# The second layer norm of a transformer block: one pass moved from VectorE to ScalarE and GpSimd, and the order of its steps changed

### What is the reference?

```python
def layer_norm(x, g, b):
    xf = x.astype(jnp.float32)
    mu = jnp.mean(xf, axis=-1, keepdims=True)
    var = jnp.mean(jnp.square(xf - mu), axis=-1, keepdims=True)
    y = (xf - mu) * lax.rsqrt(var + LN_EPS)
    return (y * g.astype(jnp.float32) + b.astype(jnp.float32)).astype(x.dtype)
...
        x = layer_norm(ALPHA * x + mod[:, 2] * mix, ln1_g[l], ln1_b[l])
        ff = squared_relu_mlp(modulate(x, mod[:, 3], mod[:, 4]), w_ff1[l], w_ff2[l])
        x = layer_norm(ALPHA * x + mod[:, 5] * ff, ln2_g[l], ln2_b[l])
```

### Which lines change?

Three things change in the last pass, for tiles 0 to 6. `mean2` and `squares` of a tile stand ahead of the take and the partial sum of the next tile's block 0, instead of behind them, and `finish2` behind the take of block 0 instead of block 1. The second pass of `finish2` is no longer done on VectorE: ScalarE multiplies the row by the reciprocal root (`rescale`, in place), and GpSimd adds the row b in place (`tensor_tensor`, two operands from SBUF). The store of the tile waits for GpSimd. The last tile is finished as before.

```diff
@@ -240,6 +240,7 @@
         v_a2, v_h2, v_xc, v_x1 = sig("v_a2"), sig("v_h2"), sig("v_xc"), sig("v_x1")
         v_sq, v_tmp, v_xf = sig("v_sq"), sig("v_tmp"), sig("v_xf")
         v_sum, v_mean, v_var2, v_rs2, v_xc2, v_y = sig("v_sum"), sig("v_mean"), sig("v_var2"), sig("v_rs2"), sig("v_xc2"), sig("v_y")
+        s_y, p_y = sig("s_y"), sig("p_y")


         WQ = [("ada", 4, 0), ("ada", 0, 1), ("win", 2, 2), ("ada", 5, 3), ("ada", 1, 0), ("ada", 6, 1), ("ada", 2, 3),
@@ -399,7 +400,7 @@
             e.dma_start(out=LN2B, in_=ln2_b.partition_broadcast(128).rearrange("p o (a b) -> p (o a) b", b=256)).then_inc(*d_ln2.up(1))
             for t in range(NT):
                 for h, (c0, c1) in enumerate(((0, 2048),) if t < NT - 1 else ((0, 1024), (1024, 2048))):
-                    e.wait_ge(*v_y.at(t, h))
+                    e.wait_ge(*(p_y.at(t) if t < NT - 1 else v_y.at(t, h)))
                     e.dma_start(out=y[t * 128:(t + 1) * 128, c0:c1], in_=X[:, t, c0:c1]).then_inc(*d_out.up(t, h))
             e.wait_ge(*d_out.at(NT - 1, 1))

@@ -447,6 +448,13 @@
                     e.wait_ge(*t_ff1.at(63, 0))
                     e.dma_start(out=WC, in_=w_ff2[15].rearrange("p (k n) -> p k n", k=16)).then_inc(*d_wc.up(0))
                 load_w(kind, i)
+
+
+            e.wait_ge(*d_ln2.at(1))
+            for t in range(NT - 1):
+                e.wait_ge(*s_y.at(t))
+                xs = X[:, t, :].rearrange("p (a b) -> p a b", b=256)
+                e.tensor_tensor(out=xs, in0=xs, in1=LN2B, op=ALU.add).then_inc(*p_y.up(t))


         def tensor_program(te):
@@ -1068,15 +1076,22 @@
                 s.wait_ge(*v_var2.at(t))
                 act(MV[t][:, 3:4], MV[t][:, 2:3], AF.Sqrt).then_inc(*s_rt2.up(t))

+            def rescale(t):
+                s.wait_ge(*v_rs2.at(t))
+                s.wait_ge(*v_xc2.at(t, 0))
+                act(X[:, t, :], X[:, t, :], AF.Identity, scale=MV[t][:, 4:5]).then_inc(*s_y.up(t))
+
             mean, fin = None, None
             for n, t in LAST:
+                if mean is not None:
+                    squares(mean)
                 if t < NT - 1:
                     part_sum(t, n)
                 if fin is not None:
-                    root2(fin)
+                    rescale(fin)
                     fin = None
                 if mean is not None:
-                    squares(mean)
+                    root2(mean)
                     mean, fin = None, mean
                 if n == 2 and t < NT - 1:
                     mean = t
@@ -1484,6 +1499,8 @@
                     if h == 0:
                         v.wait_ge(*s_rt2.at(t))
                         v.reciprocal(out=mv[:, 4:5], in_=mv[:, 3:4]).then_inc(*v_rs2.up(t))
+                    if t < NT - 1:
+                        continue
                     v.wait_ge(*v_xc2.at(t, h))
                     v.wait_ge(*v_rs2.at(t))
                     stt(xs, xs, mv[:, 4:5], LN2B[:, 2 * c0:2 * c1, :], ALU.mult, ALU.add).then_inc(*v_y.up(t, h))
@@ -1502,18 +1519,17 @@
                         v.wait_ge(*v_x1.at(NT - 1))
                     for n, t in ff2_order(p):
                         ff2_take(p, n, t)
-            mean, fin = None, None
+            mean = None
             for n, t in LAST:
+                if mean is not None:
+                    mean2(mean)
                 ff2_take(3, n, t)
                 if t == NT - 1:
                     v.wait_ge(*v_xf.at(3, n, t))
                     v.bn_stats(out=ST[t][:, n * 6:(n + 1) * 6], in_=Xb(t, n)).then_inc(*(v_sum.up(t) if n == 2 else v_st1.up(4, n)))
-                if fin is not None:
-                    finish2(fin)
-                    fin = None
                 if mean is not None:
-                    mean2(mean)
-                    mean, fin = None, mean
+                    finish2(mean)
+                    mean = None
                 if n == 2 and t < NT - 1:
                     mean = t
             finish2(NT - 1)
```

### What did one profiled run look like?

How to read it: one execution, slowest core, us unless ns; L and a number is a source line. 1 busy time by engine, 2 the same in 40 slices (tenths; PEclk the granted TensorE clock), 3 DMA queues, 4 the chain that set the end, 5 groups by cost and what they waited for, 6 DMA issues and landing times.

```text
span 1492.7 us, 21505 instructions; the slowest of 8 cores (1487.7 to 1492.7 us)
## 1 busy us (share of the span) xinstructions
PE 1351.6 (91%) x8102; PEld 653.6 (44%) x8102; DVE 646.1 (43%) x1147; ACT 340.6 (23%) x596; POOL 55.0 (4%) x101
## 2 busy tenths in 40 slices
PE   0345699999999999999999999999999999999996
PEld 0122355666544445444444444444444444444442
DVE  0011467777675675832333222343212443112677
ACT  0100256656562017311000111000111000111332
POOL 2012000000000000000000000000000000000000
PEclk9956899999999999999999999999999999999998
DMA  9999998677869994599424425335335335349222
GB/s 183 202 202 199 209 169 143 120 126 126 174 136 199 220 180 82 92 166 166 86 57 92 78 57 99 71 59 108 60 64 106 57 71 98 57 78 161 100 85 85
DMA packets 23044, 180.02 MB, mean 121 GB/s; under 512 B 3168, under 2 KB 7520, under 8 KB 12448
## 3 DMA queue, kind: packets, MB, share of 16 engines
q0 software_dynamic: 15824, 155.42, 57.2%
q1 hardware_dynamic: 7120, 23.23, 4.8%
HBM read 311.26 MB, written 8.39 MB: 214 GB/s over the span
## 4 chain that ended last, share of the span: by engine, by line
PE 83%; DMA 8%; DVE 2%; issue 2%; another core or an unknown queue 2%; ACT 1%; POOL 0%; DVEq 0%; ACTq 0%; POOLq 0%
PE ps L456 39%; PE psd L456 37%; DMA regW<-w_in 3%; DMA regW<-w_ada 3%; DMA regW<-w_ff 2%; PE ps L462 2%; PE ps L619 1%; PE ps L469 1%; DVE regC L1088 1%; PE psd L598 1%; ACT regD L872 0%; PE ps L481 0%; DVE regD L1088 0%; PE ps L491 0%
## 5 line engine op out<-in xcount | busy, mean ns | idle before, releaser
L456 PE MATMUL ps<-regC,regW 128*128 128x512 bf16 (+1 forms) x1104 | 243.2, 378 | 1.8 <-DVE regC L1093 1.8
L456 PE MATMUL psd<-regC,regW 128*128 128x512 bf16 x1040 | 230.0, 379 | 2.4 <-DMA regW<-w_ff 1.7
L456 PEld LDWEIGHTS ps<-regC,regW 128*128 128x128 bf16 x1104 | 108.3, 98 | 130.8 <-issue 4.5
L456 PEld LDWEIGHTS psd<-regC,regW 128*128 128x128 bf16 x1040 | 101.5, 98 | 126.0 <-issue 4.7
L872 ACT ACTIVATE regD<-psd 128x512 f32<-128x512 f32 x65 | 38.8, 597 | 509.0 <-PE psd L456 509.0
L456 PE MATMUL psd<-regW,regB 128*128 128x512 bf16 x512 | 121.5, 380 | 2.9 <-DMA regW<-w_ff 2.9
L456 PE MATMUL psd<-regW 128*128 128x512 bf16 x512 | 122.1, 382 | 0.0
L1088 DVE TENSOR_TENSOR regW<-regD 128x512 bf16<-128x512 f32 x64 | 44.3, 692 | 179.8 <-ACT regD L872 179.8
L1088 DVE TENSOR_TENSOR regD<-ps,regD 128x512 f32<-128x512 f32 x82 | 56.5, 690 | 134.5 <-PE ps L456 132.9
L872 ACT ACTIVATE regD<-ps 128x512 f32<-128x512 f32 (+1 forms) x95 | 59.8, 629 | 209.7 <-PE ps L456 197.8
L456 PE MATMUL ps<-regW,regB 128*128 128x512 bf16 x448 | 105.8, 379 | 0.0
(11 more groups left out here) (143 smaller groups left out, 1373.7 us busy)
## 6 DMA issues: line engine op xcount, KB each, us to landing
regW<-w_ff POOLq DMA_DIRECT2D x31, 2048.0 KB, 14.6
regW<-w_ada POOLq DMA_DIRECT2D x23, 2048.0 KB, 25.1
regW<-w_in POOLq DMA_DIRECT2D x7, 2048.0 KB, 18.7
regA<-x_tm SPq DMA_DIRECT2D x8, 1024.0 KB, 25.4
regW<-w_out POOLq DMA_DIRECT2D x4, 2048.0 KB, 20.4
regC<-xT POOLq DMA_DIRECT2D x12, 640.0 KB, 37.6
y<-regA SPq DMA_DIRECT2D x7, 1024.0 KB, 3.9
regB<-xT POOLq DMA_DIRECT2D x4, 640.0 KB, 43.4
```

Source lines behind the costliest of these rows:

```text
L456: ins = te.matmul(out, lhsT=lhs, rhs=rhs, start=(first and i == 0), stop=(last and i == len(pairs) - 1))
```

### What were the times without the change?

| what | value |
|---|---|
| median of 3 runs | 1493.79 us |
| profiled execution, its own time | 1494.42 us |
| its span, slowest core (all cores 1487.7 to 1492.7) | 1492.7 us |
| PE busy | 1351.6 us (91%) |
| DVE (VectorE) busy | 646.1 us (43%) |
| ACT (ScalarE) busy | 340.6 us (23%) |
| POOL (GpSimd) busy, all of it issuing of DMAs | 55.0 us (4%) |
| PE share of the chain that ended last | 83% |

### What happened to the run time?

The edit hardly moved the run time (+0.21%).

The changed kernel took 1495.37 us (median of 22 runs) against 1492.76 us for the kernel before, timed on the same chip; the ratio is 1.0021, with a 95% interval of 1.0011 to 1.0030. By this ratio it is slower by about 3.1 us (1.6 to 4.5). The medians are over all runs, while the ratios leave out the slow ones, in which one die showed a lower granted clock (here three of the changed kernel's 22, 1608.81 to 1726.91 us).

The account below looks back on a forecast made before the run. TensorE was taken to bound the stage until its last matmul, so only the tail could move. 1493.8 + 2.2, weighed a little towards nothing being shut out, gave 1495.3 us; 8 times in 10 between 1491.4 and 1497.6.

Parts of the forecast that it names:

- The most that the change can give: At the last block's take: VectorE, freed, would be idle and take it at about 1479.2 instead of 1481.44, gaining 2.2 us.
- The length of GpSimd's add: GpSimd's add for tile 6: guessed at about 4.7 us, between bounds of 2.35 us and three times that.
- The exclusion: GpSimd's add makes the residual add of the last tile's block 3 wait; last take 2.2 us later; chance 0.65.
- ScalarE's new pass: ScalarE's multiplication in finishing a tile: costs about 2.0 us and has room; tile 6's ends near 1477.4.
- One add or several: At the tail: only tile 6's add was reckoned, from about 1477.5 to 1482.2, with the last take near 1483.7.
- everything behind the last take: From the last block's take to the kernel's end: claimed unchanged, so no term in the sum.
- same: Outcome for the whole kernel's time: within 0.2% (3 us) of before; chance 0.67.
- slower: Outcome for the whole kernel's time: slower by more than 0.2% (3 us), as with an add near 7 us; chance 0.25.

### Why was the prediction right about the direction and the cause, and short by one term?

The forecast was 1495.3 us from a kernel before of 1493.8, a loss of 1.5 us. It was weighed from a loss of 2.2 us if GpSimd's add holds VectorE up and a gain of 2.2 us if it does not; by its own chances of 0.65 and 0.35 the weighed time would be 1494.5 us, not 1495.3. The measured loss is 3.1 us (1.6 to 4.5), the ratio 1.0021 (1.0011 to 1.0030). That the median, 1495.37 us, lies so close to the forecast is luck: the kernel before had come out 1.0 us faster beside it (1492.76), and the loss was about twice the one forecast.

Three readings are used below. The last take is VectorE's multiply that reads the last block of matmuls from PSUM; its lateness is counted from the end of the last matmul. The tail runs from that end to the end of the core's span. All are medians over the eight cores of one profiled execution.

**The main cause.** GpSimd's add of the constant row holds up VectorE's residual adds. With both operands in SBUF, a residual add of 0.69 us that meets GpSimd's add ends only 0.55 us after it; the last one stood in the record with 4.46 us. With the add left out, and VectorE's and ScalarE's programs the same, the last take started 0.17 us behind the last matmul instead of 4.86, and the tail fell from 17.03 to 12.34 us. The whole sum, from the kernel before to the changed one: the new order gives 1.27 us (last take 2.51 to 1.24), VectorE's spared pass another 1.07 us (1.24 to 0.17), the add costs 4.69 us (0.17 to 4.86), and a late last store 0.90 us: -1.27 - 1.07 + 4.69 + 0.90 = +3.25 us, against 17.03 - 13.77 = 3.26 in the tail and about 3.1 in the timed runs. The interval of the timed runs is too wide to tell a loss of 3.3 us from one of 2.4, so the 0.90 us rest on the traces.

**The most that the change can give: right.** If nothing is shut out, VectorE was to be idle when the last block comes and to gain 2.2 us, with the last take 0.27 us behind the last matmul (1479.2 against 1478.93). With the add left out that take came at 0.17, where it was 2.51 before, a gain of 2.34 us. The last store behind it cost more, see below, so the whole gain was 1.43 us in the tail.

**The length of GpSimd's add: right.** It was a guess of 4.7 us, twice VectorE's pass of 2.35, between bounds of 2.35 and three times that; measured were 4.49 to 4.54. No row of the kernel before could have priced it, so its nearness is no merit of the working. The Trainium skill, "GPSIMD Engine Reference", section "3.1 Elementwise — side-by-side cycle accounting", has 4497 ns for this operation; the trace agrees with 4516 ns on average.

**The exclusion, given 0.65: it held.** The forecast took it that GpSimd's add shuts out VectorE operations with two operands in SBUF. In the changed kernel all 48 residual adds that met the add, six on each core, ended 0.55 us behind it, whether they had started early or late in it. The limit shows too: a multiply with one operand in PSUM ran within GpSimd's add at its usual 0.69 us, and so did small operations with one operand, at 0.15 us. The Trainium skill, "SBUF — State Buffer", section "Who interferes with whom", says that a VectorE instruction with two SBUF inputs contends with a GpSimd instruction that reads SBUF; the trace agrees, with 4.46 us where 0.69 was usual. The last take was forecast 2.2 us later than before and came 2.35 us later (2.51 to 4.86). Whether a GpSimd operation that only writes would hold VectorE was not tried.

**ScalarE's new pass: right.** It was to cost about 2.0 us and to have room. It took 1.99 us, and with it in place but GpSimd's add left out no take was late.

**One add or several: only partly said.** The prediction argued from the add of tile 6, the last that GpSimd does. The add of tile 5 counts as well: it holds the last tile's block 0 for 2.76 us, and with tile 6 done wholly on VectorE the last take was still 3.57 us behind the last matmul, later than the 2.51 of the kernel before.

**The step that failed: everything behind the last take was said to be unchanged.** VectorE's own chain was (8.24 us both times), but the last store took 3.92 us instead of 3.02. One of its sixteen closing packets came 0.8 us after the others, with an instruction packet of 8,192 bytes in front of the last packets of the store. VectorE's program had become 21 instructions shorter, 2620 instead of 2641, and this packet moved from 9.0 to 1.3 us before the end of the stores, into the last one. With 21 idle waits added to VectorE and nothing else changed, the packet went back to 8.1 us and the store to 3.01 us. This term of 0.90 us was missing from the sum. Without it the loss in the tail would be 2.36 us, the size that the forecast had for the case that the exclusion holds. With it the ratio stands at the edge of 0.2%, where the prediction parted "same" (0.67) from "slower" (0.25), and the interval of 0.11 to 0.30% lies on both sides, so the runs do not tell these two apart.

### What carries over to other kernels?

Before work goes from VectorE to GpSimd, look at what VectorE runs beside it: GpSimd's 31.6 us of adds took 19.1 us from VectorE's operations with two SBUF operands, more than the 16.4 us that they spared it. Of the kernels here that compute the whole result, the one with the new order alone has the shortest tail, 12.50 us against 13.77 before, though its timed ratio, 0.9993 (0.9982 to 1.0004), does not exclude 1. Where an engine is on time in the steady state, only its last pieces count, and they can be late by a hold that began 11 us ahead of the last matmul's end, when the queue behind it has no gaps. Compare two kernels whose spans scatter by more than the effect from a fixed event near the end (here the last matmul): the tails resolved 0.1 us where the timed ratio had an interval 2.8 us wide.

### What did the runs show of the hardware that was not expected?

- The hold lasts to the end of GpSimd's add: the six residual adds that met one on a core were recorded with 2.45 to 4.60 us, and each ended 0.55 us behind GpSimd's. GpSimd's adds themselves kept their 4.49 to 4.54 us. In every case it was GpSimd that had started first, so the reverse was not seen.
- An instruction packet can delay a store of the result. A packet of 8,192 bytes within the last store made it 0.90 us longer on all eight cores, and the number of instructions in VectorE's program set when it came: 21 idle waits more moved it by some 7 us. That it is VectorE's own instruction fetch is inferred, from this and from its spacing: in the kernel before, the last three such packets on core 4 came 131, 123 and 131 of VectorE's instructions apart. That it sat on the same DMA engine as the late share of the store is inferred from the times, as the records do not name the engine. The Trainium skill, "Runtime: NRT & Kernel Launch", section "Instruction fetch mechanics", describes the refill as blocks of 16 KiB. The trace agrees for one instruction queue, with 67 packets of 16,384 bytes, and not for the one in question, whose packets have 8,192 bytes; there the measurement decides.
